# Query panels in the places of dead attention tiles, in a one-layer hybrid encoder on eight cores

## The chip, the cores and the metric

The kernel runs on all 8 cores of one Trainium2 chip. Each core works on its own rows without talking to the others. The time is that of the slowest core, in device microseconds (us); the median of three runs of the kernel before is 463.11 us (462.71 to 464.36).

## The reference, cut to what matters

One inference step of one layer over 512 prompt frames and 32 sample frames (D = 1024), all in float32:

```python
h = rmsnorm(x)
q_lat, q_rope, c_kv, k_r, q_b, k_b, v_b, gate_a, gate_b = split(h @ w_in)
o_a = mla_attend(...)            # latent attention, 8 heads, cache of 1024 for the sample
o_b = band_attend(...)           # band attention, 8 heads, learned bias
x = x + (sigmoid(gate_a) * (o_a @ w_a_proj) + sigmoid(gate_b) * (o_b @ w_b_proj)) @ w_out
# PEER: 8 heads, 2 x 128 sub-keys, 16 experts per head and token
q = rmsnorm(x) @ w_query                       # 1024 x 2048
s = einsum(q, sub_keys); top 16 of each half, top 16 of their 256 sums -> idx, g = softmax
x = x + sum_k g_k * gelu(h . expert_u[idx_k]) * expert_v[idx_k]
x = x + sigmoid(rmsnorm(x) @ w_ple_gate) * (p @ w_ple_proj)
y = rmsnorm(x)
```

## The kernel before, in words

Each core owns 64 prompt rows and 4 sample rows. It computes keys and values of all 544 tokens, then attention, gates and output projection of its own rows, then the expert stage. The own rows form three sets: A and B (32 prompt rows each) and S (the 4 sample rows).

**Weight panels.** Weights come from HBM in panels of 2 MiB ([128, 4096] float32) into a ring of five slots (`PANELS`, L62, gives each panel its slot, `USED` the products after which its slot is free). One queue, that of SP, issues them in a fixed order, by `load_panel` (L366): it waits until the panel before in the same slot is used up and issues the DMA. A wait thus holds back everything behind it on SP. Before the change query0 does not lie in the ring, but has a tile of its own in the place of the normalised input's low part, loaded at L422. The order behind it is: keys, g_fin, results o_bk and o_bv, uv_bias, band_cache, a_proj, ple_proj, b_proj, out0, out1, query1, g_ffn, pT, query2, query3, ple1, ple0. Panels query0 and query1 are group 0 of the expert heads, query2 and query3 group 1; ple0 and ple1 are the halves of `w_ple_gate`.

**Memory.** Two stacks of tiles share the memory: first those of the attention, then, over them, those of the expert stage, among them the six buffers of gathered expert rows (`expert_rows`, 1 MiB each). The MLA tiles `cT`, `cTs`, `kr4`, `krT`, `krS`, `mask`, `qrP`, `qrS`, `qlP`, `qlS` are dead once the MLA scores are made and their peaks taken. The tile `gate` lies over the last five of these.

**The expert stage.** There are 68 picks: 16 for each of four units (A and B in group 0, then in group 1) and 4 for the sample unit. For each pick POOL gathers 128 rows of 8 KB by an indirect DMA (L491), waiting for a free buffer (`expert_used`) and, at a unit's first pick, for its indices (`idx_ready`). DVE forms the dot product with the row (L1685), ACT the gelu (L1269), DVE a scaled diagonal (L1621), and PE adds the weighted second half (L1007). Gathers are 71.3 MB of the 125.6 MB that a core moves.

**Order of the work around the change.** `schedule()` (L99) writes one list of steps by hand; PE, ACT and DVE each walk it and do their share of each step. `rows` adds the output projection and transposes the rows, `hfT` takes the transposes and the norm's reciprocal, `query` is the product with two query panels (64 matmul steps), `query_copy`, `turn` and `turn_copy` bring it into place for `score`, and `part` is one of 16 pieces of the routing on DVE (top 16, comparison, product, reduction, indices). All steps of unit 0's routing come ahead of the first pick; the others stand beside picks. A step `query(at, s, g)` starts beside pick `at`, its transposes and copies two and three picks later. The products with the query weights all use `quarter_step` (L675).

Of the kernel before, what the change touches and what calls it, by code (L numbers as in the profile page):

```python
# [24 lines left out]
P = 128  # L25
# [37 lines left out]
          ("gate0", 3), ("gate1", 4), ("gate2", 0), ("gate3", 1), ("uv_bias", 3), ("band_cache", 4), ("a_proj", 2),  # L63
          ("b_proj", 3), ("out0", 2), ("out1", 4), ("ple1", 0), ("query1", 1), ("query2", 3), ("query3", 2),
          ("ple0", 4)]

# [32 lines left out]
def schedule():  # L99
# [6 lines left out]
    def query(at, s, g):  # L106
        for j, kind in enumerate(("query", "query_copy", "turn", "turn_copy")):
            beside[at + (0, 2, 2, 3)[j]].append((kind, s, g))
# [4 lines left out]

    query(1, SET_S, 0)
    query(5, SET_S, 1)
    apart(9, 11, "rep", SET_B)
# [16 lines left out]
    def routed(first, end):  # L133
        return [("part", 0, j) for j in range(first, end)]

    def queried(s):
# [4 lines left out]
             ("rep", SET_A), ("out", SET_B, 6, 8), ("out", SET_S, 0, 8), ("rep_copy", SET_A)]  # L141
    steps += routed(0, 3) + [("rows", SET_B)] + routed(3, 7) + [("hfT", SET_B)] + queried(SET_B) + routed(7, 9) + [("rows", SET_S)]
    steps += [("score", 1)] + routed(9, 13) + [("hfT", SET_S), ("score_copy", 1)] + routed(13, ROUTE_PARTS)
    for item, others in zip(items, beside):
# [15 lines left out]
def layer(nc, d):  # L160
    with ExitStack() as outer:
# [30 lines left out]
        with ExitStack() as c:  # L192
# [16 lines left out]
            rcol = sb(c, "rcol", [P, 8])  # L209
            cT = sb(c, "cT", [P, NC, SEQ])  # L210
            cTs = sb(c, "cTs", [P, NC, SAMP])

            kr4 = sb(c, "kr4", [P, TT, P])
            krT = sb(c, "krT", [P, SEQ])
            krS = sb(c, "krS", [P, MLAK])
            with ExitStack() as first:
                mask = sb(first, "mask", [P, SEQ])
                qrP = sb(first, "qrP", [P, 2, CH])
                qrS = sb(first, "qrS", [P, SR])
                qlP = sb(first, "qlP", [P, NC, HEADS, CH])  # L220
                qlS = sb(first, "qlS", [P, NC, HEADS, OS])

            gate = sb(c, "gate", [P, 2, 3, QCOLS])
            sb(c, "gate_rest", [P, 1760 - 6 * QCOLS])
            with ExitStack() as first:
# [18 lines left out]
            h_high = sb(c, "h_high", [P, KD, T], F32R)  # L244
            w_high = sb(c, "w_high", [P, KD, 512], F32R)
        diag_r = qlP[:, :, :, :].rearrange("p f h t -> p (f h t)")

        spare_v = bandV[:, :, :].rearrange("p t c -> p (t c)")
        square = [bandK[:, c, :] for c in range(4)] + [spare_v[:, c * T:(c + 1) * T] for c in range(4)]
        with ExitStack() as c:  # L250


            query0 = sb(c, "query0", [P, KD, 512])
            keys = sb(c, "keys", [P, 2 * HEADS, NK])
# [105 lines left out]
        with nc.Block("layer") as block:  # L360
            @block.sync
            def _(sp):
# [58 lines left out]
                sp.wait_ge(S("qr_turned"), 2)  # L421
                sp.dma_start(query0[:, :, :].rearrange("p k n -> p (k n)"), d["query0"]).then_inc(S("query0_in"), 16)  # L422
                load(keys[:, :, :], "keys", "ffn_in")
# [7 lines left out]
                sp.dma_start(d["o_bv"][CH:R, :], bandV[0:OS, 4, :]).then_inc(S("own_out"), 16)  # L431
                for name in ("uv_bias", "band_cache", "a_proj"):
                    load_panel(name)


# [9 lines left out]
                load(pT[:, :, 0:R], "pT", "last_in")  # L445
                for name in ("query2", "query3", "ple1", "ple0"):
                    load_panel(name)
# [10 lines left out]
            def _(pool):  # L458
# [26 lines left out]
                for i, (u, k) in enumerate(items):  # L485
                    if i >= BUFS:
                        pool.wait_ge(S("expert_used"), i - BUFS + 1)
                    if k == 0:
                        pool.wait_ge(S("idx_ready"), u + 1)
                    which = idxS[:, k:k + 1] if u == SAMPLE_UNIT else idx[:, u, k:k + 1]  # L490
                    nc.gpsimd.indirect_dma_start(buf[:, i % BUFS, :], None, d["uv"],  # L491
                                                 bass.IndirectOffsetOnAxis(which, 0)).then_inc(S(f"expert_in{i % BUFS}"), 16)

            @block.tensor
            def _(pe):
                def await_panel(name):
                    pe.wait_ge(*slot_in(name))
# [388 lines left out]
                def query_of(s, g):  # L886
                    n = nth("query", s, g)
                    if g:
                        await_panel("query2")
                        await_panel("query3")  # L890
                    else:
                        pe.wait_ge(S("query0_in"), 16)
                        await_panel("query1")
                    w = [query0 if 2 * g + i == 0 else panel(f"query{2 * g + i}", KD, 512) for i in range(2)]
                    pe.wait_ge(S("hfT_in"), s + 1)
                    if n:
                        pe.wait_ge(S("qT_in"), n)
                    else:
                        pe.wait_ge(S("mergedT_in"), 2)
                    for c in range(KD):  # L900
                        last = quarter_step(1, 0, hfT[:, c, rows_in(s)], w, c, c == 0, c == KD - 1)
                    last.then_inc(S("query_out"), 1)
# [930 lines left out]
```

## Time and profile before

| what | value |
|---|---|
| median of the runs | 463.11 us |
| profiled execution, its time | 465.05 us |
| profiled execution, span of its slowest core (core 5) | 463.3 us |
| spans of the cores in it | 454.4 to 463.3 us |
| PE busy | 323.6 us (70%) |
| DVE busy | 217.5 us (47%) |
| ACT busy | 128.3 us (28%) |
| POOL busy | 88.5 us (19%) |
| data moved by DMA | 125.64 MB, mean 271 GB/s |

Busy times overlap, so their shares say which engine works, not which one sets the end. PE is TensorE's matmuls and PEld its weight loads, DVE VectorE, ACT ScalarE, POOL GpSimd, SPq the queue of SyncE. A row of the timeline has start, duration, engine, source line, operation and tiles, and in brackets how long the engine had been idle and what ended that. All rows are of core 5, the slowest.

### The profile page before, as it was taken

How to read it: one execution, taken by the hardware profiler on the slowest of the kernel's cores; microseconds unless marked ns; L12 is line 12 of the kernel's file. 1: busy time of each engine (PE TensorE's matmuls, PEld its weight loads, DVE VectorE, ACT ScalarE, POOL GpSimd, SP SyncE). 2: the span in 40 equal slices, each digit the busy share in tenths (PEclk: the TensorE clock that was granted, in tenths of full speed). 3: DMA queues.
4: the chain of work that ended last, by engine and by line, in shares of the span. 5: the costliest groups of instructions: out<-in, count | busy, mean ns of one | idle time of the engine just before them, and what ended most of it. 6: DMA issues, size and time to landing. Idle time of an engine off the chain costs nothing.

```text
span 463.3 us, 7735 instructions; the slowest of 8 cores (454.4 to 463.3 us)
## 1 busy us (share of the span) xinstructions
PE 323.6 (70%) x3184; PEld 196.1 (42%) x3184; DVE 217.5 (47%) x603; ACT 128.3 (28%) x297; POOL 88.5 (19%) x91
## 2 busy tenths in 40 slices
PE   3999999999999999695016675765433574337463
PEld 3999956753564465363002262322100151005133
DVE  1954171010801552144066629796567745554551
ACT  4824051131331322124002201413001443013353
POOL 2500000000000000000412324354334234233200
PEclk9989899998989988999557778667555566555757
DMA  7999332069997698927999999999999999999930
GB/s 201 326 336 324 144 91 91 1 209 319 331 267 257 203 311 276 308 105 245 335 319 320 351 344 306 348 318 337 328 340 344 343 339 335 325 345 319 360 132 13
DMA packets 18292, 125.64 MB, mean 271 GB/s; under 512 B 3336, under 2 KB 4732, under 8 KB 6464
## 3 DMA queue, kind: packets, MB, share of 16 engines
q0 software_dynamic: 9792, 71.31, 45.0%
q1 hardware_dynamic: 8464, 53.83, 35.9%
q8 instruction: 25, 0.41, 0.4%
q14 instruction: 11, 0.09, 0.1%
HBM read 124.49 MB, written 0.88 MB: 271 GB/s over the span
## 4 chain that ended last, share of the span: by engine, by line
PE 49%; DMA 33%; issue 6%; DVE 6%; ACT 2%; POOL 1%; SPq 0%; DVEq 0%; ACTq 0%; POOLq 0%
DMA expert_rows<-in_uv,idx 27%; PE banks L675 10%; PE banks L156 9%; PE banks L532 6%; PE banks L1007 4%; PE banks L508 3%; PE banks L968 3%; DMA ring<-in_out 2%; DMA expert_rows<-in_uv,idxS 2%; PE banks L501 2%; DVE expert_rows L1685 2%; PE banks L882 2%; PE banks L644 2%; PE banks L591 2%; PE banks L593 2%
## 5 line engine op out<-in xcount | busy, mean ns | idle before, releaser
L1007 PE MATMUL banks<-expert_rows,diag 128*32 128x256 f32 x544 | 64.4, 562 | 117.6 <-DVE diag L1621 117.6
L1685 DVE SCALAR_TENSOR_TENSOR expert_rows<-expert_rows,hf_rep 128x1024 f32<-128x1024 f32 x68 | 83.3, 1225 | 81.1 <-DMA expert_rows<-in_uv,idx 76.3
L491 POOL DMA_INDIRECT expert_rows<-in_uv,idx x64 | 73.6, 1150 | 158.6 <-PE banks L1007 129.0
L1007 PEld LDWEIGHTS banks<-expert_rows,diag 128*32 128x32 f32 x544 | 14.7, 132 | 155.4 <-DVE diag L1621 127.0
L1269 ACT ACTIVATE act<-pre 128x1 f32<-128x1 f32 x68 | 13.6, 202 | 142.2 <-DVE expert_rows L1685 142.1
L675 PE MATMUL banks<-ring,hfT 128*32 128x256 f32 x288 | 25.2, 424 | 0.0
L675 PE MATMUL banks<-ring,h_tail 128*32 128x256 f32 x384 | 25.1, 415 | 0.0
L1621 DVE TENSOR_SCALAR diag<-const,act,g 128x32 f32<-128x32 f32 x64 | 19.0, 296 | 2.8 <-ACT act L1269 2.8
L968 PE MATMUL banks<-ring,hpT 128*32 128x128 f32 x384 | 17.5, 351 | 0.4 <-issue 0.4
L675 PEld LDWEIGHTS banks<-ring,h_tail 128*32 128x32 f32 x384 | 13.7, 117 | 8.9 <-issue 1.6
L968 PEld LDWEIGHTS banks<-ring,hpT 128*32 128x32 f32 x384 | 15.4, 147 | 3.3 <-issue 2.1
L675 PEld LDWEIGHTS banks<-ring,hfT 128*32 128x32 f32 x288 | 13.1, 125 | 6.0 <-issue 3.2
L475 POOL MEMSET oAT<- 128x112 f32 x1 | 0.2, 191 | 74.6 <-PE banks L602 74.6
L675 PE MATMUL banks<-query,hfT 128*32 128x256 f32 x96 | 11.9, 403 | 3.4 <-issue 2.8
L1269 ACT ACT_TABLE_LOAD x11 | 14.1, 1283 | 0.2
L508 PE MATMUL banks<-latent_high,h_high 128*128 128x288 f32 x40 | 8.8, 364 | 7.1 <-ACT latent_high L1052 7.1
L156 PE MATMUL banks<-ring,h_tail 128*68 128x384 f32 (+1 forms) x32 | 13.0, 561 | 0.0
L1325 DVE TENSOR_TENSOR bandK<-banks,rstd 128x272 f32<-128x272 f32 x8 | 3.5, 441 | 19.5 <-PE banks L532 15.5
L675 PE MATMUL banks<-ring,mergedT 128*32 128x256 f32 x192 | 11.6, 382 | 1.3 <-DMA ring<-in_out 1.3
L479 POOL MEMSET pT<- 128x56 f32 x1 | 0.1, 144 | 63.7 <-PE banks L156 63.7
L508 PEld LDWEIGHTS banks<-latent_high,h_high 128*128 128x128 f32 x40 | 7.5, 247 | 7.3 <-ACT latent_high L1052 7.3
L532 PE MATMUL banks<-h_high,w_high 128*128 128x272 f32 x64 | 10.2, 307 | 0.0
(284 smaller groups left out, 574.6 us busy)
## 6 DMA issues: line engine op xcount, KB each, us to landing
ring<-in_gate SPq DMA_DIRECT2D x4, 2048.0 KB, 16.4
ring<-in_query SPq DMA_DIRECT2D x3, 2048.0 KB, 10.6
ring<-in_ple SPq DMA_DIRECT2D x2, 2048.0 KB, 21.0
ring<-in_bk SPq DMA_DIRECT2D x4, 512.0 KB, 14.8
ring<-in_up SPq DMA_DIRECT2D x1, 2048.0 KB, 22.5
ring<-in_bv SPq DMA_DIRECT2D x1, 2048.0 KB, 18.9
ring<-in_bq SPq DMA_DIRECT2D x1, 2048.0 KB, 24.6
ring<-in_mla_cache SPq DMA_DIRECT2D x1, 2048.0 KB, 9.9
```

The source lines that it names most:

```text
L156: last = nc.tensor.matmul(out, lhs, rhs, start=j == 0, stop=j == n - 1)
L491: nc.gpsimd.indirect_dma_start(buf[:, i % BUFS, :], None, d["uv"], bass.IndirectOffsetOnAxis(which, 0)).then_inc(S(f"expert_in{i % BUFS}") ...
L501: return nc.tensor.transpose(out, tile, const[0:n, C_IDENT:C_IDENT + n])
L508: mm = nc.tensor.matmul(ps[:, 2 + t, 0:LATW], rows[:, c, tokens], weights[:, c, 0:LATW], start=first, stop=last)
L532: mm = nc.tensor.matmul(out, weights[:, c, f], rows[:, c, t], start=first and c == 0, stop=last and c == KD - 1)
L591: nc.tensor.matmul(out, h_high[:, c, rows], w_high[:, c, :], start=c == 0, stop=False)
L675: last = nc.tensor.matmul(ps[QUAD * a:QUAD * (a + 1), bank, first:first + QCOLS], rows, quarters(w, a)[:, c, :], start=start, stop=stop)
L968: last = nc.tensor.matmul(ps[QUAD * a:QUAD * (a + 1), (2, 4)[part], 0:P], hpT[:, c, :], quarters(ple_gate, a)[:, c, P * part:P * (part + 1 ...
L1007: last = nc.tensor.matmul(ps[QUAD * a:QUAD * (a + 1), SUM_BANK[s], 0:QCOLS], diag[:, i % 4, :], buf[:, i % BUFS, D + QCOLS * a:D + QCOLS * ...
L1269: nc.scalar.activation(act_[:, i % 4:i % 4 + 1], pre[:, i % 4:i % 4 + 1], ACT.Gelu).then_inc(S("activated"), 1)
L1621: tensor_scalar(diag[:, i % 4, :], pairs, act_[:, i % 4:i % 4 + 1], weight, ALU.mult, ALU.mult).then_inc(S("diag_ready"), 1)
L1685: nc.vector.scalar_tensor_tensor(row, row, 1.0, rep[s][:, :], ALU.mult, ALU.mult, accum_out=pre[:, i % 4:i % 4 + 1]).then_inc(S("dotted"), 1)
```

## The change

- `PANELS`: the ring's tail changes. query2 leaves the ring; query3 goes to slot 0 (behind gate2), ple1 to slot 3 (behind b_proj), ple0 to slot 2 (behind out0).
- The tile of its own that held query0 now holds query2, loaded at the same place. query0 gets a new tile over the dead MLA tiles; SP loads it behind band_cache and ahead of a_proj, with waits for the MLA scores, their peaks and the seven results. `gate` moves to the end of the memory.
- The new tile of query0 lies where expert buffers 2, 3 and 4 come to lie. So all three products with query0 come ahead of the picks: the sample's group 0 query moves from pick 1 to the steps ahead, and its group 1 query from pick 5 to pick 2. POOL waits for those three products before its third gather.
- The pieces of unit 0's routing are dealt out anew: 6 instead of 7 ahead of `hfT` of set B, 11 instead of 13 ahead of `hfT` of set S.

```diff
--- before.py
+++ after.py
@@ -61,8 +61,8 @@
 
 PANELS = [("latent", 1), ("cq", 2), ("bk", 3), ("up", 4), ("bv", 0), ("bq", 1), ("mla_cache", 2),
           ("gate0", 3), ("gate1", 4), ("gate2", 0), ("gate3", 1), ("uv_bias", 3), ("band_cache", 4), ("a_proj", 2),
-          ("b_proj", 3), ("out0", 2), ("out1", 4), ("ple1", 0), ("query1", 1), ("query2", 3), ("query3", 2),
-          ("ple0", 4)]
+          ("b_proj", 3), ("out0", 2), ("out1", 4), ("query1", 1), ("query3", 0), ("ple1", 3),
+          ("ple0", 2)]
 
 
 SLOT_OF = dict(PANELS)
@@ -111,8 +111,7 @@
         beside[at].append(what)
         beside[until].append((what[0] + "_copy",) + what[1:])
 
-    query(1, SET_S, 0)
-    query(5, SET_S, 1)
+    query(2, SET_S, 1)
     apart(9, 11, "rep", SET_B)
     apart(9, 10, "score", 2)
     query(10, SET_A, 1)
@@ -139,8 +138,9 @@
     steps = [("rows", SET_A), ("hfT", SET_A), ("out", SET_B, 0, 2), ("query", SET_A, 0), ("merge", SET_S), ("query_copy", SET_A, 0),
              ("out", SET_B, 2, 4), ("turn", SET_A, 0), ("turn_copy", SET_A, 0), ("out", SET_B, 4, 6), ("score", 0), ("score_copy", 0),
              ("rep", SET_A), ("out", SET_B, 6, 8), ("out", SET_S, 0, 8), ("rep_copy", SET_A)]
-    steps += routed(0, 3) + [("rows", SET_B)] + routed(3, 7) + [("hfT", SET_B)] + queried(SET_B) + routed(7, 9) + [("rows", SET_S)]
-    steps += [("score", 1)] + routed(9, 13) + [("hfT", SET_S), ("score_copy", 1)] + routed(13, ROUTE_PARTS)
+    steps += routed(0, 3) + [("rows", SET_B)] + routed(3, 6) + [("hfT", SET_B)] + queried(SET_B) + routed(6, 8) + [("rows", SET_S)]
+    steps += [("score", 1)] + routed(8, 11) + [("hfT", SET_S), ("query", SET_S, 0), ("score_copy", 1)] + routed(11, ROUTE_PARTS)
+    steps += [("query_copy", SET_S, 0), ("turn", SET_S, 0), ("turn_copy", SET_S, 0)]
     for item, others in zip(items, beside):
         steps += [("pick",) + item] + others
     return steps
@@ -207,21 +207,21 @@
             bandV = sb(c, "bandV", [P, TT, HEADS * 64])
             lat = sb(c, "lat", [P, TT, LATW])
             rcol = sb(c, "rcol", [P, 8])
-            cT = sb(c, "cT", [P, NC, SEQ])
-            cTs = sb(c, "cTs", [P, NC, SAMP])
-
-            kr4 = sb(c, "kr4", [P, TT, P])
-            krT = sb(c, "krT", [P, SEQ])
-            krS = sb(c, "krS", [P, MLAK])
             with ExitStack() as first:
+                cT = sb(first, "cT", [P, NC, SEQ])
+                cTs = sb(first, "cTs", [P, NC, SAMP])
+
+                kr4 = sb(first, "kr4", [P, TT, P])
+                krT = sb(first, "krT", [P, SEQ])
+                krS = sb(first, "krS", [P, MLAK])
                 mask = sb(first, "mask", [P, SEQ])
                 qrP = sb(first, "qrP", [P, 2, CH])
                 qrS = sb(first, "qrS", [P, SR])
                 qlP = sb(first, "qlP", [P, NC, HEADS, CH])
                 qlS = sb(first, "qlS", [P, NC, HEADS, OS])
 
-            gate = sb(c, "gate", [P, 2, 3, QCOLS])
-            sb(c, "gate_rest", [P, 1760 - 6 * QCOLS])
+            query0 = sb(c, "query0", [P, KD, 512])
+            sb(c, "query0_rest", [P, 960])
             with ExitStack() as first:
                 qb = sb(first, "qb", [R, HEADS * 64])
                 qbT = sb(first, "qbT", [P, PAIRS, CH])
@@ -243,6 +243,7 @@
 
             h_high = sb(c, "h_high", [P, KD, T], F32R)
             w_high = sb(c, "w_high", [P, KD, 512], F32R)
+            gate = sb(c, "gate", [P, 2, 3, QCOLS])
         diag_r = qlP[:, :, :, :].rearrange("p f h t -> p (f h t)")
 
         spare_v = bandV[:, :, :].rearrange("p t c -> p (t c)")
@@ -250,7 +251,7 @@
         with ExitStack() as c:
 
 
-            query0 = sb(c, "query0", [P, KD, 512])
+            query2 = sb(c, "query2", [P, KD, 512])
             keys = sb(c, "keys", [P, 2 * HEADS, NK])
             g_fin = sb(c, "g_fin", [P, QCOLS])
             ple_proj = sb(c, "ple_proj", [P, 2, D])
@@ -419,7 +420,7 @@
                     load_panel(name)
 
                 sp.wait_ge(S("qr_turned"), 2)
-                sp.dma_start(query0[:, :, :].rearrange("p k n -> p (k n)"), d["query0"]).then_inc(S("query0_in"), 16)
+                sp.dma_start(query2[:, :, :].rearrange("p k n -> p (k n)"), d["query2"]).then_inc(S("query2_in"), 16)
                 load(keys[:, :, :], "keys", "ffn_in")
                 for a in range(4):
                     r, n, cols = slice(QUAD * a, QUAD * (a + 1)), a // 2, slice(QCOLS * (a % 2), QCOLS * (a % 2 + 1))
@@ -429,8 +430,13 @@
                 sp.wait_ge(S("bandV_in"), TT + 3)
                 sp.dma_start(d["o_bv"][0:CH, :], bandV[CH:P, 3, :]).then_inc(S("own_out"), 16)
                 sp.dma_start(d["o_bv"][CH:R, :], bandV[0:OS, 4, :]).then_inc(S("own_out"), 16)
-                for name in ("uv_bias", "band_cache", "a_proj"):
+                for name in ("uv_bias", "band_cache"):
                     load_panel(name)
+                sp.wait_ge(S("scored"), PAIRS + 1)
+                sp.wait_ge(S("mla_peaked"), PAIRS + 1)
+                sp.wait_ge(S("own_out"), 16 * 7)
+                sp.dma_start(query0[:, :, :].rearrange("p k n -> p (k n)"), d["query0"]).then_inc(S("query0_in"), 16)
+                load_panel("a_proj")
 
 
                 sp.wait_ge(S("own_out"), 16 * 7)
@@ -443,7 +449,7 @@
                     r, cols = slice(QUAD * a, QUAD * (a + 1)), slice(QCOLS * a, QCOLS * (a + 1))
                     sp.dma_start(g_ffn[r, :], d["g_ffn"][0:QUAD, cols]).then_inc(S("ffn_in"), 16)
                 load(pT[:, :, 0:R], "pT", "last_in")
-                for name in ("query2", "query3", "ple1", "ple0"):
+                for name in ("query3", "ple1", "ple0"):
                     load_panel(name)
                 for k, s in enumerate(FINISHED):
                     sp.wait_ge(S("y_ready"), k + 1)
@@ -487,6 +493,8 @@
                         pool.wait_ge(S("expert_used"), i - BUFS + 1)
                     if k == 0:
                         pool.wait_ge(S("idx_ready"), u + 1)
+                    if i == 2:
+                        pool.wait_ge(S("query_out"), 3)
                     which = idxS[:, k:k + 1] if u == SAMPLE_UNIT else idx[:, u, k:k + 1]
                     nc.gpsimd.indirect_dma_start(buf[:, i % BUFS, :], None, d["uv"],
                                                  bass.IndirectOffsetOnAxis(which, 0)).then_inc(S(f"expert_in{i % BUFS}"), 16)
@@ -886,12 +894,12 @@
                 def query_of(s, g):
                     n = nth("query", s, g)
                     if g:
-                        await_panel("query2")
+                        pe.wait_ge(S("query2_in"), 16)
                         await_panel("query3")
                     else:
                         pe.wait_ge(S("query0_in"), 16)
                         await_panel("query1")
-                    w = [query0 if 2 * g + i == 0 else panel(f"query{2 * g + i}", KD, 512) for i in range(2)]
+                    w = [(query0, query2)[g], panel(f"query{2 * g + 1}", KD, 512)]
                     pe.wait_ge(S("hfT_in"), s + 1)
                     if n:
                         pe.wait_ge(S("qT_in"), n)
```

## Rows read from the trace of the kernel before

**Rows 1.** The page's 40 slices of the span: busy share of the DMA engines.
```profile
DMA  7999332069997698927999999999999999999930
```
**Rows 2.** The page's chain that ended last, by line.
```profile
DMA expert_rows<-in_uv,idx 27%; PE banks L675 10%; PE banks L156 9%; PE banks L532 6%; PE banks L1007 4%; PE banks L508 3%; PE banks L968 3%; DMA ring<-in_out 2%; DMA expert_rows<-in_uv,idxS 2%; PE banks L501 2%; DVE expert_rows L1685 2%; PE banks L882 2%; PE banks L644 2%; PE banks L591 2%; PE banks L593 2%
```
**Rows 3.** Busy time by stretch, gather stage: last columns PE clock, DMA share, GB/s.
```profile
260.00:440.00 180.00, 95.51 (x1036) 44.18 (x1024) 111.79 (x315) 43.19 (x116) 65.40 (x56) 0.63 0.98 336
```
**Rows 4.** The same by stretch, ahead of the gathers.
```profile
145.00:155.00 10.00, 10.00 (x47) 3.50 (x46) 2.92 (x5) 2.27 (x3) 0.00 (x0) 1.00 0.40 159
200.00:210.00 10.00, 9.76 (x143) 5.92 (x142) 5.21 (x25) 3.26 (x8) 0.00 (x0) 1.00 0.02 9
210.00:215.00 5.00, 3.99 (x67) 2.71 (x68) 3.22 (x13) 0.53 (x2) 0.00 (x0) 1.00 0.80 220
```
**Rows 5.** Timeline of SP's queue: issues of panels.
```profile
132.49 0.43 SPq L377 DMA_DIRECT2D ring<-in_band_cache  x1
...
151.34 0.33 SPq L377 DMA_DIRECT2D ring<-in_a_proj  x1
...
180.37 0.33 SPq L377 DMA_DIRECT2D ring<-in_query  x1
...
191.86 17.82 SPq L377 DMA_DIRECT2D ring<-in_query  x2
209.73 2.65 SPq L377 DMA_DIRECT2D ring<-in_ple  x2
```
**Rows 6.** DMA issues taken singly, in order of issue; last column: us to landing.
```profile
ring<-in_uv_bias SPq DMA_DIRECT2D x1, 1808.0 KB, 10.9
...
ring<-in_band_cache SPq DMA_DIRECT2D x1, 2048.0 KB, 17.7
...
ple_proj<-in_ple_proj SPq DMA_DIRECT2D x1, 1024.0 KB, 6.6
...
ring<-in_query SPq DMA_DIRECT2D x1, 2048.0 KB, 15.6
...
ring<-in_query SPq DMA_DIRECT2D x1, 2048.0 KB, 9.9
...
ring<-in_ple SPq DMA_DIRECT2D x1, 2048.0 KB, 25.1
```
**Rows 7.** Gathers: timeline of POOL and DVE; then the tile's landing times.
```profile
218.75 1.15 POOL L491 DMA_INDIRECT expert_rows<-in_uv,idx  x1 [27.13 <-DVE idx L1595]
...
221.38 0.94 POOL L491 DMA_INDIRECT expert_rows<-in_uv,idx  x1 [0.27 <-issue]
...
234.33 1.22 DVE L1685 SCALAR_TENSOR_TENSOR expert_rows<-expert_rows,hf_rep 128x1024 f32<-128x1024 f32 x1 [15.50 <-DMA expert_rows<-in_uv,idx]
...
DMA to landing us min/median/max: 7.8/12.2/26.7
```
**Rows 8.** Waits of SP's queue: us in total, times, longest.
```profile
SPq L437 <- PE banks L156: 7.0, 1, 7.0
```
**Rows 9.** Timeline of PE: first product with a_proj.
```profile
162.03 1.26 PE L675 MATMUL banks<-ring,oAT 128*32 128x256 f32 x20
```
**Rows 10.** Timeline of DVE: a routing piece and the sample rows' reciprocal.
```profile
212.70 0.69 DVE L1586 TENSOR_TENSOR hit<-hit,atf 128x512 f32<-128x512 f32 x1
...
216.69 0.17 DVE L1524 RECIPROCAL small<-small 128x1 f32<-128x1 f32 x1 [0.90 <-ACT small L1040]
```
**Rows 11.** PE: a query product (chain), the second score, a query among picks (timeline).
```profile
210.42 3.69 PE banks L675 x64
...
216.28 0.65 PE L922 MATMUL banks<-keys,qT 128*32 128x128 f32 x16
...
257.05 4.71 PE L675 MATMUL banks<-ring,hfT 128*32 128x256 f32 x64
```
**Rows 12.** Timeline of DVE: the ninth pick's dot product.
```profile
260.55 1.23 DVE L1685 SCALAR_TENSOR_TENSOR expert_rows<-expert_rows,hf_rep 128x1024 f32<-128x1024 f32 x1 [0.87 <-DMA expert_rows<-in_uv,idx]
```
**Rows 13.** Waits from 235 to 320 us.
```profile
DVE top L1538 <- ACT score L1019: 6.1, 1, 6.1
```

## The prediction

> **What bounds the kernel now.** I read the page's slices first: from slice 19 on, about 220 us to 443 us, the DMA engines stand at nine tenths or more and nothing else does [rows 1]. The chain says the same: waiting for gathered expert rows is its largest entry, 27% [rows 2]. The gather stage, read as one stretch, has the DMA share at 0.98 and moves 336 GB/s [rows 3]. So 1 MiB, one gather, costs 1.049 MB / 336 GB/s = 3.12 us there, and 2 MiB, one weight panel, 6.24 us. The stage ends when the last of 68 gathers has landed; a fixed tail follows.
>
> What counts, then, is when the first gather starts and what else is in the queues at that time. Before the stage there is a hole: 9 GB/s for the ten microseconds from 200 us, then 220 [rows 4]. The SP queue shows why. Query2 is issued at 191.86 and lands 9.9 us later, at 201.8. Query3 waits for its slot until the output projection is done, with both embedding panels right behind, at 209.73 [rows 5]. These three are 6.3 MB, and the last lands 25.1 us after its issue [rows 6], near 236. The first gather is issued at 218.75 and its rows are used at 234.33, 15.6 us later [rows 7]. A smaller hole stands at 145 to 155 us, at 159 GB/s [rows 4]: band_cache has landed at 132.49 + 17.7 = 150.19 and a_proj is issued only at 151.34 [rows 5, 6].
>
> **The change, part by part.**
>
> (a) *query2 in the early place, query0 behind band_cache.* The load at 104.8 keeps size and place, only its source is another panel: nothing. The new load of query0 is 2 MiB in the small hole, on the queue ahead of a_proj. SP first waits for the MLA scores, their peaks and the seven result transfers. The first two are done before slot 4 comes free for band_cache, as the gates' products stand behind the scores on PE. For the transfers the trace has an upper bound: SP's next wait for them, together with the band scores, lasts 7.0 us from 151.7, to 158.7, and is put down to the PE product [rows 8]. I take them to have landed before uv_bias, which was issued after them and landed 10.9 us after 132.1, at 143.0 [rows 6]. So query0 is queued behind band_cache and a_proj behind query0. One panel behind another costs, by three rows: 6.24 us at the stage's rate; 2 x (9.9 - 6.6) = 6.6 us, from a lone panel against a lone MiB; or 150.19 - 143.0 = 7.2 us, band_cache behind uv_bias [rows 3, 6]. a_proj then lands at 150.19 + 2 x 6.24, 6.6 or 7.2 = 162.7, 163.4 or 164.6, where PE starts on it at 162.03 [rows 9]. PE is late by 0.6, 1.4 or 2.6 us; I take 1.4, as lone panels are the nearest to a queue that has nearly drained. No later wait takes this back: PE's next DMA waits are out1 and query1, and both are issued when PE has finished something (query1 at 180.37 behind the last gate product, [rows 5]), so they move along. b_proj and out0 have slack, as they are not waited for.
>
> By the Trainium skill ("HBM Reference", Specifications) a core whose neighbour streams too has some 358 GB/s. By that figure, an estimate, a panel is 5.9 us, a_proj lands at 161.9, PE loses nothing and the gain below would be 1.4 us larger, a time of 455.7. The trace differs: 336 GB/s with the engines at 0.98, so the row decides.
>
> (b) *query3 in slot 0, ple1 in slot 3, ple0 in slot 2.* query3 now waits for the fourth gate product, done when query1 is issued (180.37), so it follows query1 and lands at about 180.37 + 15.6 + 1.4 + 6.6 = 204.0 [rows 5, 6]. ple1 waits for the second projection, as query2 did until 191.86, and lands behind it at about 210.6. Only ple0 still waits for the output projection: issued at about 209.7 + 1.4 = 211.1 at the latest, alone, it lands 9.9 us later, at 221.0. All panels are in before the first gather.
>
> (c) *The order of the routing.* Two of the sixteen DVE steps of the first routing, the comparison and the product on 512 elements, ran while DVE waited for the sample rows' transposes. One takes 0.69 us; with the gap to the next, 1.5 us for both. They now stand behind the reciprocal at 216.69, in front of which DVE idles for 0.90 us [rows 10], so the indices are 1.5 us later. The step moved behind the second set's transposes costs nothing: DVE waits for PE again before the sample rows. That cover is gone only if these come earlier.
>
> (d) *The sample query ahead of the picks.* It was PE work at pick 1 and is now 64 product steps behind the second score: from 216.28 + 0.65 + 1.4 = 218.3 it takes 3.69 us, as for the second set, to 222.0, or 4.71 us, as among the picks, to 223.0 [rows 11]. Its copies on ACT, under 2 us, are covered by the wait for the first gather. POOL's new wait stands before the third gather, with all later gathers behind it: due at 221.65 + (221.38 - 218.75) = 224.3 [rows 7]. It costs nothing, with 1.3 to 2.3 us to spare. The other sample query comes at pick 2 instead of pick 5: at most 4.7 us of PE, hidden behind the gathers under way, worth 3.12 us each.
>
> (e) *Gates at the end of the memory* move no instruction and add no wait: their last readers, PE's transposes, finish before the routing writes there. Nothing.
>
> **Sum.** The first gather is issued at 218.75 + 1.4 + 1.5 = 221.65. With nothing else in flight it takes 7.8 us, the shortest of the 64 with these indices, at most their median, 12.2 us, which is under load [rows 7]. I take 7.8, as one lone MiB by SP takes 6.6 [rows 6] and POOL's issue itself 1.15. First use at 229.5 against 234.33: gain 4.8 us. The ninth use came at 260.55, so eight picks took 26.2 us, 3.28 each, while panels were still arriving; at 3.12 they take 25.0: gain 1.2, bounds 0 and, as two panels less are in the way, 2.4. DVE allows it, as it still waits for DMA there, 0.87 us before the ninth [rows 12]. The other 59 picks and the tail keep their lengths. Together 6.0 us. The profiled execution has 465.05 us (span 463.3), 1.9 above the median of the runs, 463.11. It would become 459.05; the median **457.1 us**. With 0.6 of PE delay and 2.4 from the early picks the gain is 5.6 + 2.4 = 8.0. With 2.6 of delay, a first gather of 12.2 us and nothing from the early picks it is 4.8 - 1.2 - 4.4 = -0.8, a time of 463.9, but that takes all three bad ends at once.
>
> **Rivals.** *A, a smaller gain:* a_proj at the slow panel rate, 2.6 us late, and a first gather of 10 us, midway between its bounds: gain 4.8 - 1.2 - 2.2 + 1.2 = 2.6, 460.5 us. For it: 7.2 us is the only panel directly behind another at that place [rows 6], and six gathers follow each other at 1.2 us. Against: uv_bias and band_cache had results to be written beside them, and gathers are served in order. The skill's rule bears on a variant of this ("DMA: Bandwidth & Descriptors", Queues, rings and completion order): a DMA engine takes turns, packet by packet, between the queues that have work. The trace agrees where ple0 and the first gathers overlap: 25.1 us for a panel that lands in 9.9 alone [rows 6].
>
> *B, the picks' own work becomes the bound:* once in the picks up to 320 us DVE waits 6.1 us for a score that comes from PE through ACT [rows 13], while rows lie ready. If picks that get their rows earlier run into this wait earlier and it lengthens by what they gained, 4.8 us, only 1.2 is left: 461.9 us. Against: the order of the work at picks 9 to 12 is unchanged and one query leaves the picks.
>
> *C, slower:* the seven result transfers land late, SP sits in that wait and a_proj is held behind it. The trace only excludes landing after 158.7 [rows 8]. At that end query0 is issued at 158.7, lands 9.9 us later and a_proj 6.6 us behind it, at 175.2: PE is 13.2 us late instead of 1.4, and the time is 457.1 + 11.8 = 468.9 us. It decides from a landing at 158.7 - 5.8 = 152.9 us on, where the whole gain is gone. Against: uv_bias, queued behind them, was in at 143.0.
>
> **How the numbers follow.** The forecast's case has 0.65, its own range is 455.1 to 459.2; A has 0.15, B 0.12, C 0.06; a larger gain than 8.0 has 0.02. Half a per cent is 2.3 us, about what a measurement can tell from no change; faster by more means under 460.8. That takes the forecast, the larger gain and two thirds of A: 0.77. No change takes the rest of A and B: 0.17. Slower is C: 0.06. The range 454.8 to 461.7 holds the forecast, A and, by the bounds of the early picks, about half of B.
>
> **What would show it.** Right: query3 issued within 2 us of query1; no stretch of ten microseconds under 20 GB/s around 205; first gather issued 2 to 4 us later than 218.75 yet used at 228 to 231; eight picks in some 25 us; PE waiting 1 to 3 us for a_proj; POOL not waiting for the query at its third gather. Wrong: the use of the first gather after 233, a SP wait for results beyond 150, a longer stall at pick 12, or under 330 GB/s at 260 to 440.

## The result, and the profile after

The changed kernel takes 456.62 us (median of four runs, 455.71 to 457.97), the one before 463.14 us (four runs, 462.71 to 464.36) on the same chip: a ratio of 0.986, interval 0.983 to 0.989. The forecast was 457.1. On two other chips, below, the same change left the time of the slowest core where it was, and several terms of the forecast's sum were off.

On the chips of the experiments one or more neighbouring pairs of cores (0 and 1, 2 and 3, and so on) show in most executions a lower mean granted clock (0.70 to 0.77, the others mostly 0.785 to 0.81) and 5 to 30 us more. The tables therefore take from each execution the pairs with both cores at 0.775 or more, and give the mean span of the slower core of such a pair, with the number of pairs; the interval of a difference is two standard errors, each pair counted as a measurement of its own. With any limit from 0.765 to 0.785 in place of 0.775 these means move by 0.2 us at most.

The page's slices of the changed kernel (core 0, the slowest, span 456.2 us, time 457.97), to be laid beside [rows 1]:

```profile
DMA  7999450089999987984699999999999999999910
```

The hole at 145 to 155 us is closed, and behind 200 us one short dip is left. By stretch, same core (PE, PEld, DVE, ACT, POOL busy, then PE clock, DMA share, GB/s), against [rows 3, 4]:

```profile
145.00:155.00 10.00, 10.00 (x61) 3.27 (x64) 3.43 (x7) 3.40 (x6) 0.14 (x1) 1.00 0.97 315
200.00:205.00 5.00, 5.00 (x72) 3.23 (x75) 4.00 (x20) 1.77 (x4) 0.00 (x0) 1.00 0.80 318
205.00:210.00 5.00, 4.33 (x80) 2.91 (x76) 3.14 (x15) 0.26 (x1) 0.00 (x0) 1.00 0.49 157
210.00:215.00 5.00, 3.76 (x70) 2.40 (x66) 1.74 (x4) 2.94 (x8) 0.00 (x0) 1.00 0.65 272
215.00:220.00 5.00, 2.71 (x46) 1.31 (x38) 1.46 (x6) 2.48 (x7) 2.22 (x3) 1.00 0.00 0
220.00:225.00 5.00, 0.00 (x0) 0.00 (x0) 0.54 (x1) 0.00 (x0) 3.62 (x4) 0.69 0.91 297
260.00:430.00 170.00, 89.06 (x968) 40.20 (x964) 107.05 (x304) 42.14 (x111) 60.22 (x53) 0.62 0.98 335
```

The gather stage keeps its rate, 335 GB/s. All panels are in before the first gather: nothing moves from 215 to 220. The queue of SP, against [rows 5]:

```profile
136.43 0.33 SPq L438 DMA_DIRECT2D query<-in_query  x1
146.90 0.33 SPq L378 DMA_DIRECT2D ring<-in_a_proj  x1
...
178.13 0.33 SPq L378 DMA_DIRECT2D ring<-in_query  x1
...
181.49 0.61 SPq L378 DMA_DIRECT2D ring<-in_query  x1
190.40 16.16 SPq L378 DMA_DIRECT2D ring<-in_ple  x2
```

query3 goes out 3.4 us behind query1. The longest new wait of SP is for the results, in us as total, times, longest, and it ends ahead of the load at 136.43:

```profile
SPq L437 <- DMA o_bv<-bandV: 7.4, 1, 7.4
```

PE does wait for a_proj, and its 96 steps then take 7.07 us, where the same core took 5.36 in the kernel before (timeline of PE, core 0):

```profile
156.69 1.07 PE L683 MATMUL banks<-ring,h_tail 128*32 128x256 f32 x16
159.90 7.07 PE L683 MATMUL banks<-ring,oAT 128*32 128x256 f32 x96 [2.13 <-DMA ring<-in_a_proj]
```

The routing's tail on DVE, which now has the comparison and the product behind the reciprocal, and the gathers on POOL (timelines, core 0; against [rows 7, 10]):

```profile
212.26 0.42 DVE L1529 TENSOR_TENSOR hfT<-banks,gain 128x256 f32<-128x256 f32 x1 [2.44 <-PE banks L509]
213.58 0.16 DVE L1532 RECIPROCAL small<-small 128x1 f32<-128x1 f32 x1 [0.90 <-ACT small L1048]
213.66 0.67 DVE L1588 TENSOR_TENSOR hit<-partf,const 128x512 f32<-128x512 f32 x1
214.44 0.69 DVE L1594 TENSOR_TENSOR hit<-hit,atf 128x512 f32<-128x512 f32 x1
215.16 0.69 DVE L1597 TENSOR_REDUCE pick<-hit 128x32 f32<-128x512 f32 x1
...
224.46 1.22 DVE L1693 SCALAR_TENSOR_TENSOR expert_rows<-expert_rows,hf_rep 128x1024 f32<-128x1024 f32 x1 [7.86 <-DMA expert_rows<-in_uv,idx]
```
```profile
217.17 1.15 POOL L499 DMA_INDIRECT expert_rows<-in_uv,idx  x1 [27.01 <-DVE idx L1603]
218.62 0.94 POOL L499 DMA_INDIRECT expert_rows<-in_uv,idx  x1 [0.31 <-issue]
219.86 0.94 POOL L499 DMA_INDIRECT expert_rows<-in_uv,idx  x1 [0.30 <-issue]
```

From first issue to first use there are now 7.3 us, not 15.6. The third gather follows the second at the usual spacing, on this core and on the seven others, so POOL's new wait does not bind here.

### The profile page after: what moved, and what is told of

Its sections match the earlier page's. It is cut to its first block, busy times and chain, and to the rows that moved or that the text cites. A ratio compares the mean times of both kernels' runs of the same rounds, so it can differ in the third digit from the quotient of the medians.

```text
span 456.2 us, 7736 instructions; the slowest of 8 cores (446.7 to 456.2 us)
## 1 busy us (share of the span) xinstructions
PE 318.7 (70%) x3184; PEld 189.7 (42%) x3184; DVE 217.8 (48%) x603; ACT 128.5 (28%) x297; POOL 85.7 (19%) x91
## 4 chain that ended last, share of the span: by engine, by line
PE 45%; DMA 39%; issue 6%; DVE 4%; ACT 2%; POOL 2%; SPq 1%; DVEq 0%; POOLq 0%; ACTq 0%
DMA expert_rows<-in_uv,idx 29%; PE banks L683 11%; PE banks L156 8%; PE banks L540 6%; PE banks L1015 4%; DMA ring<-in_a_proj 3%; DMA expert_rows<-in_uv,idxS 3%; DMA h<-in_xT 3%; DMA ring<-in_out 2%; PE banks L509 2%; PE banks L890 2%; PE banks L516 2%; POOL expert_rows L499 2%; PE banks L652 2%; PE banks L599 2%
## 5 line engine op out<-in xcount | busy, mean ns | idle before, releaser
L1015 PE MATMUL banks<-expert_rows,diag 128*32 128x256 f32 x544 | 66.4, 578 | 112.9 <-DVE diag L1629 112.9
L499 POOL DMA_INDIRECT expert_rows<-in_uv,idx x64 | 70.9, 1107 | 153.8 <-PE banks L1015 124.3
L1015 PEld LDWEIGHTS banks<-expert_rows,diag 128*32 128x32 f32 x544 | 14.1, 134 | 154.6 <-DVE diag L1629 138.7
L683 PE MATMUL banks<-query,hfT 128*32 128x256 f32 x192 | 23.8, 402 | 1.8 <-issue 1.1
L683 PE MATMUL banks<-ring,hfT 128*32 128x256 f32 x192 | 23.6, 402 | 0.0
L683 PEld LDWEIGHTS banks<-query,hfT 128*32 128x32 f32 x192 | 13.0, 118 | 10.9 <-issue 5.1
L976 PE MATMUL banks<-ring,hpT 128*32 128x128 f32 x384 | 16.0, 340 | 0.0
L516 PE MATMUL banks<-latent_high,h_high 128*128 128x288 f32 x40 | 7.7, 330 | 7.4 <-ACT latent_high L1060 7.4
L683 PEld LDWEIGHTS banks<-ring,hfT 128*32 128x32 f32 x192 | 11.7, 118 | 0.0
## 6 DMA issues: line engine op xcount, KB each, us to landing
ring<-in_ple SPq DMA_DIRECT2D x2, 2048.0 KB, 12.5
```

Source lines behind the costliest of these rows:

```text
L516: mm = nc.tensor.matmul(ps[:, 2 + t, 0:LATW], rows[:, c, tokens], weights[:, c, 0:LATW], start=first, stop=last)
L683: last = nc.tensor.matmul(ps[QUAD * a:QUAD * (a + 1), bank, first:first + QCOLS], rows, quarters(w, a)[:, c, :], start=start, stop=stop)
L976: last = nc.tensor.matmul(ps[QUAD * a:QUAD * (a + 1), (2, 4)[part], 0:P], hpT[:, c, :], quarters(ple_gate, a)[:, c, P * part:P * (part + 1 ...
L1015: last = nc.tensor.matmul(ps[QUAD * a:QUAD * (a + 1), SUM_BANK[s], 0:QCOLS], diag[:, i % 4, :], buf[:, i % BUFS, D + QCOLS * a:D + QCOLS * ...
```

## The experiments

Twelve runs on three chips. First the kernel before, profiled again.

> The kernel before, unchanged, for a trace that can be set beside that of the changed kernel core by core. Both theories: within 0.3% of 463.1 us; the hole of ten microseconds under 20 GB/s ahead of the first gather on every core; no wait of PE for a_proj.

Its whole executions took 477.94 and 479.53 us, not the 463.1 expected; the kernel before and all edits ran at 464.0 to 486.4 us on this chip, so only differences at equal clock are read from here on. In the profile cores 2 to 5 ran at 0.775 or more. On them the first a_proj product starts at 151.7 to 154.6 us without a wait, where on core 5 of [rows 9] it started at 162.03. The clock ahead of it differs (core 5, first the profile of the prediction, then this one):

```profile
100.00:150.00 50.00, 50.00 (x416) 24.99 (x418) 12.42 (x30) 11.89 (x22) 0.00 (x0) 0.89 0.95 299
```
```profile
100.00:150.00 50.00, 50.00 (x451) 24.68 (x449) 15.46 (x35) 15.09 (x27) 0.08 (x1) 1.00 0.99 310
```

**Two edits on the changed kernel, alone and together.** One gives the routing its old deal back:

```diff
-    steps += ... routed(3, 6) ... routed(6, 8) ...
-    steps += [("score", 1)] + routed(8, 11) + ... + routed(11, ROUTE_PARTS)
+    steps += ... routed(3, 7) ... routed(7, 9) ...
+    steps += [("score", 1)] + routed(9, 13) + ... + routed(13, ROUTE_PARTS)
```

The other puts a_proj ahead of query0 on SP:

```diff
                 for name in ("uv_bias", "band_cache"):
                     load_panel(name)
+                load_panel("a_proj")
                 sp.wait_ge(S("scored"), PAIRS + 1)
...
-                load_panel("a_proj")
```

> The changed kernel with the routing pieces dealt out as before (13 instead of 11 ahead of the sample rows' transposes). Theory (the end follows the first gather): the comparison and the product, 0.67 and 0.69 us, run in the 2.4 us in which DVE now idles ahead of the sample rows' transposes, the first gather is issued 1.4 to 1.5 us earlier, and the time falls by about 1.5 us to 455.1. Rival (the memory that two cores share sets the end, not the start of the gathers): first gather earlier, but the time within 0.5 us of 456.6.

> The changed kernel with query0 loaded behind a_proj instead of ahead of it. Theory: the wait of 1.6 to 2.4 us that PE has for a_proj on cores 0 to 2 goes, the hole at 145 to 155 us comes back, query0 lands by 168 us, long before its use near 190, and the time falls by 0 to 2 us, on the slowest cores by what they waited for a_proj. Rival (query0 then delays out0 or out1, for which PE waits next): the first gather is issued no earlier and the time is 456.6 or above.

> Both edits: routing dealt out as before, query0 behind a_proj. Theory: the two gains add up, first gather 1.5 to 3.5 us earlier than in the changed kernel, time 453.5 to 455.0 us. Rival (shared memory sets the end): 456 us or above, and the gathers are slower in turn, over 3.2 us each.

| chip of e0 to e3, slower core of a pair | us | pairs |
|---|---|---|
| before | 454.93 | 18 |
| old deal of the routing | 453.64 | 9 |
| query0 behind a_proj | 451.92 | 9 |
| both | 449.77 | 11 |

Against the kernel before these are -1.3 +/- 1.1, -3.0 +/- 1.1 and -5.2 +/- 1.0 us. The changed kernel itself did not run on this chip, so what each edit is worth against it can't be read here; on the next chip it ran along.

> The changed kernel, unchanged, as the mark for the three kernels that run with it on the same chip. Theory: 0.986 of the kernel before, 456.6 us where that one has 463.1.

> The changed kernel with the routing dealt out as before and query0 behind a_proj, set beside the changed kernel on one chip. Theory: both waits went, but the third gather now waits for the sample's query product (seen with the routing alone dealt out), so only the first two gathers start earlier: 0.5 to 2 us below the changed kernel. Rival (the memory that two cores share sets the end): no difference above 0.5 us.

> The changed kernel with ple1 back behind the output projection (slot 4, behind out1), so two panels instead of one are issued at that point, and the hole ahead of the gathers is one panel wider. Theory (what fills the hole is what was gained): 2 MiB more at the start of the gathers, 6.2 us of transfer less the 1 to 3 us in which the queues are idle before the first gather's data, so 3 to 5.5 us above the changed kernel. Rival (the picks' own work or the shared memory sets the end): less than 1 us above.

> The changed kernel with one needless panel of 2 MiB loaded into the free slot 4 while the first picks run. Theory (the gather stage is bound by DMA from end to end): 6.2 us above the changed kernel, the transfer time of 2 MiB at 336 GB/s. Rival (DVE and PE bound the picks around pick 12, so rows wait in the buffers there): less than 3 us above.

The edit of e6 is one slot, so that ple1 waits for the output projection again; that of e7 adds a needless panel beside the gathers, behind the load of ple0, once the second unit's indices are ready:

```diff
-          ... ("query3", 0), ("ple1", 3),
+          ... ("query3", 0), ("ple1", 4),
```
```diff
+                sp.wait_ge(S("idx_ready"), 2)
+                sp.dma_start(ring[:, 4, 0:SLOT], d["ple0"]).then_inc(S("extra_in"), 16)
```

| chip of e4 to e7, slower core of a pair | us | pairs | against |
|---|---|---|---|
| before | 453.74 | 20 | |
| the changed kernel | 453.85 | 11 | before: +0.1 +/- 1.0 |
| both edits | 449.13 | 15 | before: -4.6 +/- 0.8 |
| ple1 late | 453.82 | 11 | changed: 0.0 +/- 1.3 |
| needless panel | 459.52 | 14 | changed: +5.7 +/- 1.1 |

Here the change brings nothing to the slower core of a pair, where 0.986 was expected, and what it could have brought comes back with the two edits: 4.7 +/- 0.9 us below the changed kernel, over twice the most that was expected of e5 (2). In the mean of both cores of a pair the changed kernel is 1.5 +/- 1.0 us below the one before (449.3 and 450.8). Core 5 of e4 shows the place (first lines of two stretches around the wait for a_proj, columns as above):

```profile
154.00:160.00 6.00, 0.56 (x8) 0.33 (x12) 3.73 (x13) 1.25 (x4) 0.00 (x0) 0.68 0.97 345
160.00:164.00 4.00, 4.00 (x56) 1.93 (x52) 0.00 (x0) 0.00 (x0) 0.00 (x0) 0.63 1.02 363
```

DMA is full and PE stands still: it was ready at 153.54 and waited 5.9 us. query0 landed at 152.8, a_proj at 159.4: 6.6 us for a panel behind a panel, which is the price that the prediction took.

The expectation of e6, 3 to 5.5 us more, missed: the move of ple1 is worth nothing that this comparison can see. That is the rival's figure, but that the picks' own work sets the end, which the rival names first, is ruled out by e7 below. With it late, core 5 has an idle queue up to 205 and more in it behind (e6, then the last stretch of e4):

```profile
200.00:205.00 5.00, 5.00 (x68) 3.28 (x68) 3.94 (x20) 1.92 (x4) 0.00 (x0) 1.00 0.00 0
205.00:210.00 5.00, 4.40 (x80) 2.93 (x76) 3.07 (x16) 0.26 (x1) 0.00 (x0) 1.00 0.32 105
210.00:215.00 5.00, 3.76 (x69) 2.42 (x65) 1.61 (x5) 2.69 (x6) 0.00 (x0) 1.00 0.96 321
215.00:220.00 5.00, 2.98 (x50) 1.49 (x42) 1.74 (x6) 2.63 (x8) 2.08 (x2) 1.00 0.97 410
```
```profile
215.00:220.00 5.00, 3.82 (x66) 1.98 (x58) 2.47 (x7) 2.63 (x8) 1.46 (x2) 1.00 0.02 3
```

Both panels are issued at 206.55 and the first gather at 217.44, 10.9 us later. Two panels at 336 GB/s are 12.5 us, so nearly all of them is in by then, and the first use comes 8.2 us behind the gather's issue instead of 7.4: the pair of ple panels loses 0.8 us there, within what the comparison of spans can't see. e7 prices what comes into the gather stage itself: 2 MiB at 336 GB/s is 6.2 us, as expected, and 5.7 +/- 1.1 were measured. There every byte costs its time. What query3's new slot alone is worth was not tried.

**A third chip**, for the question whether the wait for a_proj alone takes the gain, and for the last part not yet tried:

> The changed kernel once more, as the mark for the kernels of this call. On cores whose clock is undisturbed PE waits 2.7 to 6 us for a_proj (seen in the earlier run of it), against none in the kernel before.

> The changed kernel with query0 behind a_proj, alone, beside the changed kernel on one chip. Theory (the a_proj wait is passed on whole): on cores with an undisturbed clock no wait for a_proj, the first gather of the later core of each pair 4 to 6 us earlier than in the changed kernel, and the slower core's span 3 to 6 us shorter. Rival (the DMA queue is full until out1 anyway, so the wait only moves to out1 or query1): the waits of PE for out1 and query1 grow by as much and the first gather stands where it stood.

> Both edits, beside the one alone. Theory: the routing pieces bring the first gather another 1.4 us forward and the time down by 0.5 to 1.5 us; the best of all kernels here. Rival: the third gather, which then waits for the sample's query product, takes it back, no difference above 0.3 us.

> The changed kernel with the sample's second query product at pick 5, as before, instead of pick 2. Theory (PE work among the first picks is hidden behind the gathers): within 0.5 us of the changed kernel. Rival (PE's 64 steps at pick 2 hold back the first buffers): 1 to 2 us below it.

```diff
-    query(2, SET_S, 1)
+    query(5, SET_S, 1)
```

| chip of e8 to e11, slower core of a pair | us | pairs | against |
|---|---|---|---|
| before | 457.71 | 36 | |
| the changed kernel | 457.70 | 21 | before: 0.0 +/- 0.9 |
| query0 behind a_proj | 453.81 | 24 | changed: -3.9 +/- 0.8 |
| both edits | 452.25 | 15 | before: -5.5 +/- 1.1 |
| sample query at pick 5 | 457.97 | 21 | changed: +0.3 +/- 0.9 |

Ratios of whole executions against before exist for three of these: 0.992 (0.986 to 0.997) for e9, 1.003 (0.993 to 1.013) for e11 and 1.030 (1.020 to 1.041) for e10. The last can't be set against the table: none of e10's seven executions had all four pairs at 0.775 or more, while all four of before that it is compared with had. So that both edits are the fastest rests on the pairs, and on one execution of e5 with all its pairs there, 451.12 us. In the mean of both cores of a pair e8 is again 1.4 +/- 1.0 us below before, though its slower core is not.

Core 3 in e8 and in e9, SP and PE:

```profile
137.64 0.33 SPq L438 DMA_DIRECT2D query<-in_query  x1
143.93 0.33 SPq L378 DMA_DIRECT2D ring<-in_a_proj  x1
```
```profile
156.26 1.07 PE L683 MATMUL banks<-ring,h_tail 128*32 128x256 f32 x16
162.27 6.89 PE L683 MATMUL banks<-ring,oAT 128*32 128x256 f32 x96 [4.93 <-DMA ring<-in_a_proj]
```
```profile
143.22 0.33 SPq L378 DMA_DIRECT2D ring<-in_a_proj  x1
143.68 0.34 SPq L439 DMA_DIRECT2D query<-in_query  x1
```
```profile
154.52 1.07 PE L683 MATMUL banks<-ring,h_tail 128*32 128x256 f32 x16
155.41 5.36 PE L683 MATMUL banks<-ring,oAT 128*32 128x256 f32 x96
```

The SP instructions are the same, in another order. In e8 PE stands for 4.93 us and then works 1.53 us longer on the same 96 steps; in e9 neither is there, and this core's first gather is issued at 216.18 instead of 221.67. Over the eight cores the first gather comes at 216.0 us in the mean in e8 and at 213.3 in e9; on cores 1, 3, 4 and 7, the slower of each pair in e8, it is 4.8 us earlier.

That is less than PE was spared. In the mean of the eight cores PE is through with these 96 steps at 166.4 us in e8 and at 159.1 in e9, 7.3 us earlier, of which 2.8 are left at the first gather. So the rival of e9, that the wait moves to out1 and query1, came in part. PE, core 3, first e8, then e9:

```profile
188.36 1.93 PE L683 MATMUL banks<-ring,mergedT 128*32 128x256 f32 x32 [1.57 <-DMA ring<-in_out]
...
195.83 0.44 PE L683 MATMUL banks<-query,hfT 128*32 128x256 f32 x2 [2.68 <-issue]
```
```profile
179.89 3.13 PE L683 MATMUL banks<-ring,mergedT 128*32 128x256 f32 x32 [3.09 <-issue]
...
190.33 0.41 PE L683 MATMUL banks<-query,hfT 128*32 128x256 f32 x2 [1.96 <-issue]
```

In e9 the first half of out1 is issued at 169.31 us instead of 177.69, but takes 10.5 us instead of 6.6 and lands at 179.8, and query1, issued at 171.93 instead of 180.31, takes 18.3 us instead of 15.4 and lands at 190.2. PE starts at 179.89 and 190.33. Its idle times of over 0.4 us from 163 us to its first query product add up to 2.4 us in e8 and 5.4 in e9, in the mean of the eight cores.

**How long PE waits depends on its own pace.** Four profiles of kernels with query0 ahead of a_proj, by core:

| PE clock, 100 to 150 us | wait for a_proj, us |
|---|---|
| 1.00 (18 cores: all of e7 and e8, two of e4) | 2.4 to 6.1 |
| 0.93 (after, cores 0 to 3) | 2.1, 2.4, 1.7, 0.3 |
| 0.89 (after, cores 4 to 7) | 0.4, none, none, none |
| 0.81 and 0.88 (six cores of e4) | none |

The panels move at 290 to 320 GB/s at each of these clocks, so a slower PE hides a queue that a faster one runs into.

## Why the prediction was right and where it was wrong

**What bounds the kernel:** right. The gather stage kept 0.98 and 335 GB/s, and e7 made it a measured price, 5.7 us for 2 MiB beside the gathers.

**(a) The panel ahead of a_proj:** the place of the wait and the price of the panel were right (6.6 us on core 5 of e4), the term "PE is late by 1.4 us" was not, as a term for the kernel. It was read from one core of one profile, whose PE had a granted clock of 0.89 there and reached a_proj at 162.03 [rows 9]. At clock 1.00 PE is there by 151.7 to 154.6 in the kernel before, and the wait is 2.4 to 6.1 us. What is more, the wait has an echo: 17 of those 18 cores took 6.7 to 8.1 us instead of 5.36 for the product behind it. e9 measured the whole term at 3.9 +/- 0.8 us, net of what the waits for out1 and query1 take back: that no later wait takes the delay back does not hold, as out1's first half and query1 are issued with PE, 8.4 us earlier on core 3 of e9 than of e8, but took 3.9 and 2.9 us longer to land. In the first profile of the changed kernel, where the clock is 0.93 and 0.89 as in the one of before (0.94 and 0.89), it was at most 2.4 and on five of eight cores under 1. The upper bound that I gave the term, 2.6, came from rates of the DMA alone; the other side, when PE could be ready, had no bound at all.

**(b) query3 and ple1:** on core 0 query3 lands at 200.9 (204.0 forecast), ple1 at 206.2 (210.6). The holes are filled as forecast. But e6 shows no loss with ple1 late: two panels behind the output projection are nearly in before the first gather, so of the changes to the ring's tail the part that moves ple1 is worth 0.0 +/- 1.3 us. I had credited the change with all panels being in, without asking how many would have been in anyway.

**(c) The routing, 1.5 us later:** right. Behind the reciprocal stand two more steps of 0.7 us, while DVE idles 2.44 us ahead of the transposes' copy. Giving it back, with a_proj in order, is worth 1.6 us on the third chip (452.25 against 453.81) and 2.2 on that of e0 to e3 (449.77 against 451.92), each known to 1.0 or 1.1 us.

**(d)** is right as far as it was measured: POOL's third gather did not wait on any core of the changed kernel's first profile, and putting the other sample query back to pick 5 changed the time by 0.3 +/- 0.9 us. The room was as small as forecast: in the profiles of the kernels with both edits, where the indices come 1.5 us earlier, the third gather did wait on 16 of 24 cores, 0.1 to 1.5 us beyond its usual spacing. What the first sample query costs ahead of the picks, and **(e)**, were not tried.

**The sum.** Two terms of it failed besides. The first gather, alone in the queues, is used 5.7 to 7.5 us after its issue, not 7.8: 0.3 to 2.1 us better than forecast. The eight first picks, forecast at 25.0 instead of 26.2 us, gained nothing: on cores 0 to 3 they took 25.2 to 26.4 before and 25.2 to 26.8 after. Why was not tried. The balance of the first chip, in the mean of the eight cores of its two profiles: the first gather is issued 1.5 us later (214.9 for 213.4) and used 6.9 us earlier (221.5 for 228.4), where 2.9 and 4.8 were forecast. At clock 1.00 it is used 6.8 us after its issue instead of 15.2, and is issued some 8.4 us later (mean 216.0 in e8 on eight cores; 207.6 in e0 on cores 2 to 5), so first use is at 222.8 in both. Those are two chips, so the agreement is an illustration; the tables are the measurement. With both edits, on the chip of e0 (e3, cores 4 to 7), it is issued at 210.0, still 2.4 us later than in e0, and used at 216.9, 5.9 us earlier, while the time falls by 5.2 +/- 1.0.

**The signs.** Of those that the prediction named, these came: no stretch of ten microseconds under 20 GB/s around 205, no wait of POOL at its third gather, SP's wait for results over before 150, the wait at pick 12 no longer (5.4 us on core 0, 5.5 on core 5, against 6.1), 335 GB/s in the gather stage. These did not: query3 goes out 3.4 us behind query1, not within 2; on core 5, from which the forecast was read, the first gather is issued 4.5 us earlier than 218.75 and not 2 to 4 later, at 214.24, and used at 219.93, not 228 to 231; eight picks take 26.7 us on core 0, not some 25; three cores do not wait for a_proj at all.

**A row read too broadly.** The 25.1 us set beside the rule that a DMA engine takes turns between queues hold mostly ple0's own queue: query3, issued at 209.33, lands after 10.6 us, ple1 after 16.9, and ple0, issued at 210.75, at 235.9. What bears on the rule is that the first gather, issued at 218.75, was in use at 234.33, before the panel ahead of it had landed, and that ple0 came 9.3 us behind ple1, where a panel behind a panel otherwise took 6.6.

**What the 6.5 us of the result are.** There the a_proj term was small, so more of the gain stayed. In the two profiles cores 0 and 1 have 456.9 and 456.2 us for the slower, cores 2 and 3 have 455.5 and 452.7; it is cores 4 to 7, at 0.89 from 100 to 150 us in both, that went from 463.3 and 462.3 to 455.8 and 453.0. But part of this cannot be the change: on core 5 the gate panels, ahead of all that it touches, are issued at 94.72 before and at 91.30 after, with 0.96 and 1.00 as the clock from 50 to 100 us. How much of the 6.5 us is the change stays open. The forecast of 457.1 was met, but in part by luck: its terms were off in both directions, and on two other chips, at clock 1.00 ahead of a_proj, the same change measures 0.1 +/- 1.0 and 0.0 +/- 0.9 us.

**The rivals.** A named the place (a_proj late), but its price of 2.6 us was under what full clock shows. It came nearest on the other chips, for more than its reason. B did not come: the wait it rests on, for the score at pick 12, is 5.4 to 5.5 us on cores 0 and 5 after the change, where it was 6.1, and the gather stage stayed at its rate. C did not come: the transfers SP waits for, 7.4 us on core 0, end before 136.43, well ahead of band_cache's landing at 148.17.

**The best version** is the changed kernel with both edits: on three chips 4.6 to 5.5 us below the kernel before, and on two 4.7 +/- 0.9 and 5.5 +/- 1.1 below the changed one. It keeps what the change is for and takes back its two measured costs, though not all of the delay: the first gather is still 2.4 us later than in e0.

## What to carry to other kernels

When a load is put into a hole of the queue, look at who is behind it on the same queue and give it the last place that its own reader allows: query0 is read some 33 us after a_proj (192.95 and 159.90 on core 0 of the changed kernel) and stood ahead of it. Read the slack of the engine behind a transfer at its fastest granted clock, on more than one core, since the transfer does not slow down with the engine; and ask whether a wait that is taken away comes back at the next load on the same queue. And before a load is credited with leaving a crowded stretch, count how many would have fitted ahead of it anyway.

## What the runs showed of the hardware

**A wait costs more than its length.** PE was busy from 100 to 150 us without a gap on core 5 of e4. During its wait of 5.9 us the granted clock falls from 1.00 (2.4 GHz) to 0.50 (1.2 GHz), where it is from 156.5 to 162.4 us, and is back at 1.00 from 163.4; the rows above show the means, 0.68 and 0.63. The product takes 7.09 us; after 4.93 us of waiting (e8, core 3) it took 6.89. It is not strict: core 1 of the changed kernel's first profile waited 2.42 us and took 5.39, core 0 beside it waited 2.13 and took 7.07.

**Cores of a pair share, and part.** In the kernel before, core 4 moved 426 GB/s from 208 to 210 us, while core 5 moved 8 (DMA share and GB/s are the last two columns):

```profile
208.00:210.00 2.00, 1.41 (x26) 0.76 (x19) 0.60 (x1) 0.47 (x1) 0.00 (x0) 1.00 0.99 426
```
```profile
208.00:210.00 2.00, 1.75 (x28) 0.99 (x20) 1.09 (x4) 0.21 (x1) 0.00 (x0) 1.00 0.03 8
```

In the gather stage, where both load, it is 336. By the Trainium skill ("HBM Reference", Specifications) a core that streams alone gets about 425 GB/s and one of two about 358: the first figure agrees, the second is above the row. It is not a fixed half either: in e6 core 5 moved 410 GB/s from 215 to 220 us while core 4 moved 336. With the change the two cores of a pair drift apart (e8: 446.1 and 458.1 us for cores 2 and 3; before, on the first chip: 454.8 and 455.5), so the slower core of a pair gains less than the mean of both: +0.1 and 0.0 us on the two chips, against -1.5 and -1.4. Why they part was not tried.
